# Both halves of 256 tokens in one matmul of 512 columns, for 44 projection tiles of a hybrid decoder

**Trace summary.** The page is one execution under the profiler, slowest core; times in us unless marked ns, Lnnn a source line. Parts: engine busy times, 40 slices in busy tenths (PEclk is TensorE's granted clock), DMA queues, the critical chain, the costliest instruction groups (busy, mean ns, idle before and its releaser), DMA issues.

```text
span 1024.2 us, 24053 instructions
## 1 busy us (share of the span) xinstructions
PE 1001.9 (98%) x8103; PEld 982.1 (96%) x8103; DVE 724.6 (71%) x2687; ACT 441.4 (43%) x1169; POOL 55.6 (5%) x122
## 2 busy tenths in 40 slices
PE   7899999999999999999999999999999999999995
PEld 7899999999999999999999999999999999999995
DVE  5683267677788877778777667577774786588874
ACT  5673222322333333443343544325565365545552
POOL 0100000000000000000000001000000100000002
PEclk9999999999999999999999999999999999999998
DMA  8864289988878877776866686899661524234424
GB/s 271 276 183 120 65 248 268 291 260 249 253 219 265 253 234 230 229 218 206 247 198 182 190 256 191 227 284 279 193 196 55 157 77 150 94 103 145 124 84 167
DMA packets 254522, 203.33 MB, mean 199 GB/s; under 512 B 12481, under 2 KB 207671, under 8 KB 253751
## 3 DMA queue, kind: packets, MB, share of 16 engines
q1 hardware_dynamic: 253934, 200.67, 65.7%
q10 hardware_dynamic: 464, 1.12, 0.3%
HBM read 189.98 MB, written 11.76 MB: 197 GB/s over the span
## 4 chain that ended last, share of the span: by engine, by line
PE 91%; DMA 2%; DVE 2%; ACT 2%; issue 2%; POOL 0%; DVEq 0%; SPq 0%; POOLq 0%; ACTq 0%
PE z L1101 71%; PE z L1127 8%; PE o_ps L1197 2%; PE s_ps L1160 2%; PE t_ps L1147 2%; DMA w_raw<-in_w_mem_kv_dram 2%; PE t_ps L1187 1%; PE s_ps L1165 1%; PE o_ps L1202 1%; DVE w_lo L1685 1%; PE s_ps L1033 1%; PE o_ps L1206 1%; PE o_ps L1246 1%; ACT w_hi L1355 1%; DMA pages<-in_cache_mem_k_dram 1%
## 5 line engine op out<-in xcount | busy, mean ns | idle before, releaser
L1101 PE MATMUL z<-act_hi,w_hi 128*128 128x260 f32 (+1 forms) x2048 | 442.1, 292 | 1.1 <-DVE w_lo L1685 1.1
L1101 PE MATMUL z<-act_hi,w_lo 128*128 128x260 f32 (+1 forms) x2048 | 423.1, 283 | 0.0
L1101 PE MATMUL z<-act_lo,w_hi 128*128 128x260 f32 (+1 forms) x2048 | 422.2, 283 | 0.0
L1101 PEld LDWEIGHTS z<-act_hi,w_hi 128*128 128x128 f32 x2048 | 322.2, 189 | 7.3 <-issue 2.8
L1101 PEld LDWEIGHTS z<-act_lo,w_hi 128*128 128x128 f32 x2048 | 320.7, 189 | 0.0
L1101 PEld LDWEIGHTS z<-act_hi,w_lo 128*128 128x128 f32 x2048 | 320.3, 189 | 0.0
L1685 DVE TENSOR_TENSOR w_lo<-w_raw,w_hi 128x512 fp32r<-128x512 f32 x302 | 207.2, 688 | 134.7 <-ACT w_hi L1355 133.7
L1355 ACT ACTIVATE w_hi<-w_raw 128x512 fp32r<-128x512 f32 x302 | 186.3, 626 | 201.6 <-PE z L1101 173.6
L1874 DVE CUSTOM_DVE_ANT_0 pages<-pages,q_bc 128x128 f32<-128x128 f32 x640 | 144.5, 288 | 23.0 <-DMA pages<-in_cache_k_win_dram 14.1
L1903 DVE SCALAR_TENSOR_TENSOR v_acc<-pages,dec_a,v_acc 128x256 f32<-128x256 f32 x224 | 94.5, 479 | 1.9 <-DMA pages<-in_cache_v_diff_dram 1.8
L1482 ACT ACTIVATE probs<-probs,st_n 128x128 f32<-128x128 f32 (+3 forms) x48 | 26.8, 558 | 80.1 <-DVE st_n L1813 79.6
(11 more groups left out here) (236 smaller groups left out, 1123.3 us busy)
## 6 DMA issues: line engine op xcount, KB each, us to landing
w_raw<-in_w_in_dram SPq DMA_DIRECT2D x224, 256.0 KB, 4.5
pages<-in_cache_k_diff_dram SPq DMA_DIRECT2D x128, 256.0 KB, 4.9
pages<-in_cache_v_diff_dram SPq DMA_DIRECT2D x128, 256.0 KB, 3.8
w_raw<-in_w_out_dram SPq DMA_DIRECT2D x64, 256.0 KB, 2.9
w_raw<-in_w_mem_kv_dram SPq DMA_DIRECT2D x32, 256.0 KB, 6.1
cat<-in_x_prompt_dram SPq DMA_DIRECT2D x8, 1024.0 KB, 7.9
q_bc<-q_rows_dram SPq DMA_DIRECT2D x32, 256.0 KB, 6.6
pages<-in_cache_mem_k_dram SPq DMA_DIRECT2D x16, 256.0 KB, 6.5
```

The costliest lines, as they stand in the source:

```text
L1101: last = nc.tensor.matmul(zb[:, bank, 0:b - a], lhs[:, w], rhs[:, kt, a:b], start=(kt == 0 and m == 0), stop=(kt == KT - 1 and m == 2))
```

**Timings so far.**

| | before |
|---|---|
| time, median of 3 | 1022.7 us (1021.93 to 1022.92) |
| span of the profiled execution | 1024.2 us |
| TensorE (PE) busy | 1001.9 us, 98%, 8103 matmuls |
| VectorE (DVE) busy | 724.6 us, 71% |
| ScalarE (ACT) busy | 441.4 us, 43% |
| GpSimd (POOL) busy | 55.6 us, 5% |
| mean granted TensorE clock | 0.994 |
| chain that ended last | 91% PE, of it 71% the matmuls of line 1101 |
| DMA | 203.33 MB, mean 199 GB/s |

**Reference program.**

```python
h = rms_norm(x, g_norm)                       # prompt (512, 2048), sample (8, 2048)
z = einsum('bsd,de->bse', h, w_in)            # w_in (2048, 7168)
qd, kd, vd, gd, qw, kw, vw, gw, qm, gm = split(z)
od = diff_attention(qd, kd, vd)               # 4 heads, q and k in two halves of 128, v 256
ow = dilated_window_attention(qw, kw, vw)     # 4 heads of 128
om = attention_over_memory(qm, mk, mv)        # 4 heads of 128, 256 memory tokens
cat = concat(rms_norm(od) * silu(gd), ow * silu(gw), om * silu(gm))
y = rms_norm(x + einsum('bse,ed->bsd', cat, w_out))
return y, kd, vd, kw, vw, mk, mv              # new keys and values too
```

**Patch.** For 44 tiles that aren't in pairs (all q, k and v tiles of the input projection, and the first four output tiles), the tokens are cut at 264 instead of 260. Tokens 264 to 519 of the high and of the low part are multiplied with hi in one matmul of 512 columns: the two results lie beside each other in bank 1, and lo x hi is accumulated on the first. So a block of input rows takes five matmuls of 264, 264, 512, 264 and 256 columns. ScalarE copies tokens 264 to 519 from the second half of the bank, and tokens 0 to 263 from bank 0, in two instructions. One slot later VectorE adds the first half of bank 1 to the copied tile; this addition, not ScalarE's copy, now frees the z buffer and marks the tile as ready. The high and low parts of the tokens become one buffer, so that one matmul can read both.

```diff
+CUT = 264
+WIDE = TOK - CUT
+def joined(n):
+    kind, _, c = TILES[n]
+    return len(UNITS_OF_TILES[UNIT_OF[n]]) == 1 and (kind[0] in "qkv" or (kind == "y" and c == 0))
...
+        if joined(n):
+            put(s + 1, "low", n, 0.45)
...
-    rank = {"ynat": 5.5, "norm": 8, "evac": 0, ...
+    rank = {"low": 0, "ynat": 5.5, "norm": 8, "evac": 0, ...
...
-        act_hi = sb("act_hi", [P, KT, TOK], F32R)
-        act_lo = sb("act_lo", [P, KT, TOK], F32R)
+        act = sb("act", [P, 2, KT, TOK], F32R)
+        act_hi, act_lo = act[:, 0, :, :], act[:, 1, :, :]
...
+                    if joined(n):
+                        first, end = kt == 0, kt == KT - 1
+                        both = zb[:, 1, :].rearrange("p (a t) -> p a t", a=2)
+                        nc.tensor.matmul(zb[:, 0, 0:CUT], hi[:, w], act_hi[:, kt, 0:CUT], start=first, stop=False)
+                        nc.tensor.matmul(zb[:, 0, 0:CUT], hi[:, w], act_lo[:, kt, 0:CUT], start=False, stop=False)
+                        nc.tensor.matmul(both, hi[:, w], act[:, :, kt, CUT:TOK], start=first, stop=False)
+                        nc.tensor.matmul(zb[:, 0, 0:CUT], lo[:, w], act_hi[:, kt, 0:CUT], start=False, stop=end)
+                        last = nc.tensor.matmul(both[:, 0, :], lo[:, w], act_hi[:, kt, CUT:TOK], start=False, stop=end)
+                        continue
...
+                def parts(dst):
+                    nc.scalar.activation(dst[:, CUT:TOK], zb[:, 1, WIDE:2 * WIDE], ACT.Copy)
+                    nc.scalar.activation(dst[:, 0:CUT], zb[:, 0, 0:CUT], ACT.Copy).then_inc(s_low, 1)
...
-                    nc.scalar.activation(two(kT_t[:, key_slot(kind, h, c), :]), zz, ACT.Copy).then_inc(free, 1)
+                    parts(kT_t[:, key_slot(kind, h, c), :])
...
+            def low_add(n):
+                kind, h, c = TILES[n]
+                u = UNIT_OF[n]
+                if kind[0] == "q":
+                    tile = cat_t[:, cat_slot(kind, h, c), CUT:TOK]
+                elif kind[0] == "k":
+                    tile = kT_t[:, key_slot(kind, h, c), CUT:TOK]
+                else:
+                    tile = tall[:, h % 2 if kind == "y" else 0, CUT:TOK]
+                dve.wait_ge(s_low, LOWS[n] + 1)
+                nc.vector.tensor_tensor(tile, tile, z[u % 2][:, 1, 0:WIDE], ALU.add).then_inc(s_zfree[u % 2], 1)
...
-                    elif kind == "evac" and TILES[what] in KEPT:
+                    elif kind in ("evac", "low") and (kind == "low") == joined(what) and TILES[what] in KEPT:
                         keep(what)
```

More of the change, by code:

```diff
@@ L418, in plan @@
         put(IN_END + T_SPLIT_AT[j], "T", ("split", j))
-    rank = {"ynat": 5.5, "norm": 8, "evac": 0, "part": 0, "sum": 0, "P": 1, "B": 2, "D": 3, "C": 4, "A": 5, "do": 7, "dk": 8, "dv": 8}
+    rank = {"low": 0, "ynat": 5.5, "norm": 8, "evac": 0, "part": 0, "sum": 0, "P": 1, "B": 2, "D": 3, "C": 4, "A": 5, "do": 7, "dk": 8, "dv": 8}
     used = {"tb": 1, "ob": 0, "sb": 0}
@@ L471 @@
         KEPT[_tile] = len(KEPT) + 1
+LOWS = {n: i for i, n in enumerate(n for n in range(N_TILES) if joined(n))}
 TANHS = {n: i for i, n in enumerate(n for n, t in enumerate(TILES) if t[0][0] == "g")}
@@ L665, in hybrid_decoder @@
         s_tanh = sem("gate_tanh")
+        s_low = sem("low_part_copied")
         s_bias = [sem("bias_loaded0"), sem("bias_loaded1")]
@@ L1369, in evac @@
                         act.wait_ge(s_pfull, 3 * N_PREP)
-                    nc.scalar.activation(two(cat_t[:, cat_slot(kind, h, c), :]), zz, ACT.Copy).then_inc(free, 1)
+                    parts(cat_t[:, cat_slot(kind, h, c), :])
                 elif kind[0] == "k":
@@ L1384, in evac @@
                         act.wait_ge(s_keep, KEPT[TILES[prev]])
-                    nc.scalar.activation(two(tall[:, 0, :]), zz, ACT.Copy).then_inc(free, 1)
+                    parts(tall[:, 0, :])
                 elif kind == "gm":
@@ L1407, in evac @@
                     if c == 0:
-                        nc.scalar.activation(two(tall[:, h % 2, :]), zz, ACT.Copy).then_inc(free, 1)
+                        parts(tall[:, h % 2, :])
                     else:
@@ L2098, in slot @@
                         evac(what)
+                    elif kind == "low":
+                        low_add(what)
                     elif kind == "mem":
```

**Forecast.** The prediction took TensorE's matmul stream to bound the kernel: 1022.7 us, less 8.4 us for 704 matmuls saved, plus 1.4 us for stalls, gives 1015.7 us. Its range was 1011.5 to 1020.5 us.

**After the run.** New time over old: 1.0103, so slower.

The changed kernel takes 1033.1 us (median of 4, 1031.88 to 1034.64) against 1022.8 us of the kernel before in the same runs: a ratio of 1.0103, with a 95% interval of 1.009 to 1.0116. It is slower by 10.3 us.

What follows compares the result with a forecast made beforehand.

Steps and rivals of the forecast that it cites:

- the 1.4 us allowed: TensorE's turns of new keys and values, two dozen, and sample-token rows: stalls of a few tenths of a microsecond, 1.4 us added.
- the gain of the stream: TensorE's projection stream: five matmuls instead of six per block of 128 weight rows, 704 matmuls fewer, 8.4 us less.
- TensorE bounds the kernel: Where the change acts, TensorE is busy 40 of each 40 us listed; only a shorter matmul stream saves time.
- The fixed part of a matmul: Per-matmul cost on TensorE beyond its columns: about 12 ns, taking 107 of 118 ns for 256 columns at 2.4 GHz.
- The steeper reading: Slope of the 256- and 264-column rows alone, 0.35 ns per column: 29 ns fixed, 20 us saved; trusted less.
- The additions need some 20 us of VectorE: 44 additions over 256 columns, 0.48 us each, spread over the projection; VectorE has room except at 300 to 340 us.
- The strongest way to the other side: VectorE, nearly full around 300 us, gets a slot late; some 24 turns wait 0.5 us each: 12 us lost, 1026 us.
- The case slower: Whole kernel slower than before by over 0.2%; chance 0.09.

**Why the forecast of 1015.7 us was wrong.**

The main cause: the addition was put one slot of the schedule later in VectorE's order, behind the work that VectorE still had from the slot before, and TensorE's turn (transposition) of the keys and values stands in that same slot. In 11 turns TensorE waited 8.7 us for it, and the stretches around these waits are 10.7 us longer than in the kernel before (sum of the differences of 11 quarters with the turn behind them). With the addition one slot earlier and nothing else changed the kernel took 1020.8 us instead of 1033.1 us. With no addition (hi x lo is left out for tokens 264 to 519) it took 1020.0 us, and with 15.4 us of other work on VectorE in its place, for which nobody waited, 1020.3 us. With the planner's cost of the addition set to nothing, so that the cache work stood where it stood before, it still took 1032.8 us. So it was the place of the addition in VectorE's order and the wait on it, not its work.

The forecast was 17.4 us too low. 9.3 us of this are the waits (10.7 us against the 1.4 us allowed), some 5.5 us the gain of the stream (8.4 us forecast, some 2.9 us in the trace), and the remaining 2.6 us, made up of small terms, are only in part explained.

Point by point:

- "TensorE bounds the kernel, so only a shorter stream of matmuls brings time." Right. What was found of the gain and the loss lay in that stream or in pauses of it.
- "The fixed part of a matmul is 12 ns, and 704 of them are 8.4 us." This step failed in size. It rested on one column per cycle of 2.4 GHz, 107 ns for 256 columns out of 118. Starts after a matmul of 512 columns lie 232.7 ns apart and after one of 256 118.0 ns: 0.448 ns per column, which leaves 3.3 ns fixed. A block of 128 rows got 4.5 ns shorter; times 704 this is 3.2 us, and the kernel without the addition was 3.2 us faster than the one before (0.8 to 4.4 us by the interval). With the wide matmul taken apart again it took 1035.4 us instead of 1033.1 us; the time alone isn't clear of the noise, but 8.4 us more would be. In the Trainium skill, "TensorE: Matmul & The Clock Gate", section "Back-to-back issue gap", the isolated distance at full clock is N / 2.4 + 2.5 ns; its fixed part would give an estimate of 1.8 us for 704 matmuls. The trace agrees with the small fixed part (3.3 ns), not with the 0.417 ns per column (0.448 ns). The prediction had only 256 and 264 columns in its rows; what it did wrong was to fill a slope that eight columns couldn't give with a nominal rate, and to call the rest overhead. The steeper reading that it mentioned and trusted less, 29 ns and 20 us, was further off.
- "The additions need some 20 us of VectorE, which has room." Nearly right, and beside the point: they took 0.41 us each, 18 us in all, and such a load without a wait cost nothing that could be measured.
- "The turns wait for the addition in the same slot, two dozen of them a few tenths of a microsecond each where VectorE runs late; I allow 1.4 us in all." This is the step that turned the result round. The mechanism was named, its size was wrong by a factor of six to eight: 8.7 us of waits, 10.7 us with what is lost around them. Neither the few tenths nor the 1.4 us was worked out from a row of what VectorE had ahead. What counts is when VectorE comes to the addition, not how long the addition is. Eleven turns waited 0.2 to 1.65 us each, four of them 0.97 to 0.99 us, where, in the one that was followed in full, 1.7 us of products with cached keys and a low part of 0.68 us stood ahead.
- "The strongest way to the other side: VectorE late by a slot, 24 turns wait 0.5 us each, 1026 us." This was what happened, in fewer and longer waits (11 of 0.8 us on average), and not where VectorE was nearly full: from 300 to 340 us no turn waited, and the longest wait, 1.65 us, came at 673 us, where VectorE was busy 24 of 40 us (640 to 680 us). The case slower had been given a chance of 9%. With the stream's gain at its true 3.2 us instead of 8.4 us the same rival would have read 1022.8 - 3.2 + 12 = 1031.6 us, close to the measured 1033.1 us. That closeness is partly luck, since 24 x 0.5 us is neither the number nor the length of the waits.

The sum from the traces, from 75 us on: waits in the 11 turns and around them +10.7 us, one longer stretch in which TensorE waits for ScalarE to sum cached values +1.35 us, the shorter stream some -2.9 us (by the starts in a block 3.2 us), the rest +1.1 us; 10.2 us. The wait for ScalarE (2.0 us long here, 1.5 us in the kernel without additions, 0.7 us before) and the rest weren't taken apart, so their cause stays open.

**What to carry to other kernels.**

A wait that moves from one engine to another costs by the place of the new instruction in that engine's order, not by its length. Before a step is put "one slot behind", count what that engine still has ahead of it at that moment, and whether the one that waits is the bottleneck; putting the step ahead of work that nobody needs yet turned a loss of 10 us into a gain of 2 us here, without a single instruction less. And before an overhead per instruction is multiplied by hundreds, it has to come from widths that are far apart: 256 against 264 columns fixed neither the rate nor the remainder.

**What the runs showed of the hardware.**

Matmuls in fp32r at the full granted clock started 118.0 ns after one of 256 columns and 232.7 ns after one of 512. That is 0.448 ns per column, not the 0.417 ns that the prediction assumed, and a line through the two leaves only some 3 ns fixed, although each matmul has its own load of weights (7399 of each in the trace).

A pause of TensorE can have a price behind it. With the turns of keys and values put one slot later than in the changed kernel, TensorE stood for 2.81 us at 289 us. The window that follows (busy us of PE, PEld, DVE, ACT, POOL, then the granted clock, DMA share, GB/s):

```profile
289.11 0.27 PE L1249 MATMUL t_ps<-ident,dc 128*32 128x128 f32 x1 [2.81 <-ACT v_nat L1491]
```

```profile
289.50:293.00 3.50, 3.50 (x17) 3.26 (x16) 3.39 (x23) 0.00 (x0) 0.00 (x0) 0.54 0.28 66
```

The granted clock is 0.54 there, mostly the lower level of 1.2 GHz, and 14 matmuls started in 3.5 us, where some 24 do at 715 ns for five. A block of five took 1.30 us there. The same stretch of 3.4 us at half clock follows the wait of 3.2 us near the start of the kernel before, a wait of 2.2 us near the start of the kernel with the addition one slot earlier, one of 2.7 us in the kernel with the wide matmul in two, and one of only 1.9 us in the kernel with the planner's cost at nothing. By an estimate from the two levels each such stretch costs 1.7 us beside the pause. It doesn't follow each pause: the second wait of 2.8 us with the turns one slot later had no half clock behind it, nor had one of 2.5 us with the planner's cost at nothing, nor the waits of 1.65 and 2.0 us of the changed kernel. What decides it these runs don't show.
